# Weighted tokens in three split products, index keys in the opening stage, a ring of ten

### What does this kernel compute?

```python
u = rms_norm(x, norm_gain)
q_sb,k_sb,v_sb,z_sb, q_sa,k_sa,v_sa,z_sa, q_ix,k_ix,w_ix, g_sb,g_sa = split(u @ w_in)
# stick-breaking branch, 8 heads of 128, strictly causal
z = q_sb @ k_sb.T * scale;  after = reversed exclusive cumsum of log_sigmoid(-z)
o_sb = exp(log_sigmoid(z) + after) @ v_sb
# sparse branch: 16 index heads of 64 choose 128 keys for each query
score = sum_h relu(q_ix . k_ix) * w_ix;  top = top_k(score, 128)
o_sa = softmax(q_sa @ k_sa.T * scale - slope * distance, over top) @ v_sa
y_b = (o_b * silu(z_b)) @ w_branch_b          # b = sb, sa
h = x + (sigmoid(g_sb) * y_sb + sigmoid(g_sa) * y_sa) @ w_out
return rms_norm(h, final_norm_gain)
```

### What was edited?

- `weighted_step` takes each product as three float32r products: high half of the tokens by high half of the weights, high by low, low by high. ScalarE makes the high halves (a copy to float32r), VectorE the low ones (a subtraction). The high half of the tokens lies where `xt` was and is made as the sa scores finish with it; the low half is written over `xs`. The weights' halves are made as they leave PSUM.
- The index keys and index weights, with their slot, move from behind the sb scores to the opening stage, between the slots of q_sb; the tokens are all turned before the first of these. q_ix is turned ahead of the last sb score step. The index dots go with the last four slots of q_sa.
- The own tokens are read once (`x_res`, 512 KB, kept to the end for the residual); before there were two reads of `x_own`, and `x_res` behind v_sa.
- The ring has 10 slots, before 11.

```diff
-RAW_RING = 11
+RAW_RING = 10
-STREAM = [("x", kt) for kt in range(QT)] + [("q_sb", s) for s in range(8)]
+STREAM = [("x", kt) for kt in range(QT)] + [("q_sb", 0), ("kix", 0)] + [("q_sb", s) for s in range(1, 8)]
+TOKENS_AFTER = {3: 0, 5: 1, 7: 2}
     if k == 0:
-        STREAM.append(("kix", 0))
         STREAM += [("q_sa", s) for s in range(8)]
+    xn_hi, xn_lo = at("xn_hi", [QT, D_MODEL], R, tok), at("xn_lo", [QT, D_MODEL], R, tok + 32 * K)
+    xres = at("xres", [2, BANK], F, region(4 * K))
-    a_sb = at("a_sb", [SCORES], F, at_sb)
+    a_sb_hi, a_sb_lo = at("a_sb_hi", [SCORES], R, at_sb), at("a_sb_lo", [SCORES], R, at_sb + 5 * K)
-    a_sa = at("a_sa", [SCORES], F, idx)
+    a_sa_hi, a_sa_lo = at("a_sa_hi", [SCORES], R, idx), at("a_sa_lo", [SCORES], R, idx + 5 * K)
@@ SyncE, GpSimd
-            sp.dma_start(xo[0:OWN, :], x_own).then_inc(xown_loaded, 16)
+            sp.dma_start(xres[:, :, :].rearrange("p c n -> p (c n)"), x_res).then_inc(xres_loaded, 16)
             used(pool, ("v_sa", 7))
-            pool.dma_start(xres[:, :, :].rearrange("p c n -> p (c n)"), x_res).then_inc(xres_loaded, 16)
@@ ScalarE
+            def turned_weights_hi(kt, k):
+                act.wait_ge(a_turned, QT * k + kt + 1)
+                w = TURNED_ROWS[kt]
+                A((a_sb_hi, a_sa_hi)[k][:, KEYS_AT[kt]:KEYS_AT[kt] + w], turned_bank(kt, k)[:, 0:w], ACT.Copy
+                  ).then_inc(a_hi_ready, 1)
+            def tokens_hi(kt):
+                act.wait_ge(z_step, KT + QT * (kt + 1))
+                A(xn_hi[:, kt, :], xs[:, kt, :], ACT.Copy).then_inc(xn_hi_ready, 1)
-            act.dma_start(xo[OWN:P, :], x_own).then_inc(xdup_loaded, 16)
+            turned_tokens_lower(3)
+            index_halves()
+            index_keys_hi()
             sums_out("q_sb")
-            turned_tokens_lower(3)
...
             sums_out("q_sa")
+            turned_weights_hi(0, 0)
+            turned_weights_hi(1, 0)
             query_out("q_sa", 1)
+            turned_weights_hi(2, 0)
+            turned_weights_hi(3, 0)
...
+                if s in TOKENS_AFTER:
+                    tokens_hi(TOKENS_AFTER[s])
+            tokens_hi(3)
             weighted_out(0, 0)
             soft_exponents()
...
+                if 3 <= s < 7:
+                    turned_weights_hi(s - 3, 1)
@@ VectorE
             def turned_weights(kt, k):
-                dve.wait_ge(a_turned, QT * k + kt + 1)
-                w = TURNED_ROWS[kt]
-                V.tensor_copy((a_sb, a_sa)[k][:, KEYS_AT[kt]:KEYS_AT[kt] + w], turned_bank(kt, k)[:, 0:w]
-                              ).then_inc(a_ready, 1)
+                dve.wait_ge(a_hi_ready, QT * k + kt + 1)
+                hi, lo = ((a_sb_hi, a_sb_lo), (a_sa_hi, a_sa_lo))[k]
+                c = slice(KEYS_AT[kt], KEYS_AT[kt] + TURNED_ROWS[kt])
+                V.tensor_tensor(lo[:, c], turned_bank(kt, k)[:, 0:TURNED_ROWS[kt]], hi[:, c].bitcast(F), ALU.subtract
+                                ).then_inc(a_ready, 1)
+            def tokens_lo(kt):
+                dve.wait_ge(xn_hi_ready, kt + 1)
+                V.tensor_tensor(xn_lo[:, kt, :], xs[:, kt, :], xn_hi[:, kt, :].bitcast(F), ALU.subtract
+                                ).then_inc(xn_lo_ready, 1)
...
             turned_tokens_upper(3)
+            index_gain()
+            index_keys_lo()
+            index_weights()
...
-            index_gain()
+            index_queries_lo()
             for part in range(3):
                 log_weights(part)
-            index_queries_lo()
-            index_keys_lo()
-            index_weights()
...
             picked()
+            for kt in range(4):
+                tokens_lo(kt)
             row_maxima()
@@ TensorE
+                hi, lo = ((a_sb_hi, a_sb_lo), (a_sa_hi, a_sa_lo))[k]
                 for kt in range(QT):
-                    m = mm(STEP[d % 2][:, P * kt:SEQ], xs[:, kt, P * d:P * d + P],
-                           (a_sb, a_sa)[k][:, KEYS_AT[kt]:KEYS_AT[kt] + TURNED_ROWS[kt]], start=kt == 0, stop=kt == QT - 1)
+                    if t == 0:
+                        pe.wait_ge(xn_lo_ready, kt + 1)
+                    o = STEP[d % 2][:, P * kt:SEQ]
+                    c, r = slice(P * d, P * d + P), slice(KEYS_AT[kt], KEYS_AT[kt] + TURNED_ROWS[kt])
+                    mm(o, xn_hi[:, kt, c], hi[:, r], start=kt == 0)
+                    mm(o, xn_hi[:, kt, c], lo[:, r])
+                    m = mm(o, xn_lo[:, kt, c], hi[:, r], stop=kt == QT - 1)
...
             for kt in range(QT):
                 turn_tokens(kt)
-                dense("q_sb", 2 * kt)
-                dense("q_sb", 2 * kt + 1)
+            dense("q_sb", 0)
+            index_keys()
+            dense("q_sb", 1)
+            index_keys_total()
+            dense("q_sb", 2)
+            index_weights()
+            for s in range(3, 8):
+                dense("q_sb", s)
             turn("q_sb")
...
                 score_step(14, key)
+                if key == "k_sb":
+                    turn("q_ix")
                 score_step(15, key)
...
-            turn("q_ix")
-            index_keys()
-            dense("q_sa", 0)
-            index_keys_total()
-            index_weights()
-            for s in range(1, 5):
+            for s in range(4):
                 dense("q_sa", s)
-                index_dots(2 * s - 2)
-                index_dots(2 * s - 1)
-            dense("q_sa", 5)
+            for s in range(4, 8):
+                index_dots(2 * s - 8)
+                index_dots(2 * s - 7)
+                dense("q_sa", s)
             index_total()
-            for s in range(6, 8):
-                dense("q_sa", s)
```

More of the change, by code:

```diff
@@ L94, in build @@
     x_all = given("x_all", (QT, P, D_MODEL))
-    x_own = given("x_own", (OWN, D_MODEL))
     x_res = given("x_res", (P, UNIT))
@@ L115, in build @@
     xt, xs = at("xt", [KT, SEQ], F, tok), at("xs", [QT, D_MODEL], F, tok + 32 * K)
-    xres, fgain = at("xres", [2, BANK], F, tok), at("fgain", [2, BANK], F, tok + 4 * K)
+    xn_hi, xn_lo = at("xn_hi", [QT, D_MODEL], R, tok), at("xn_lo", [QT, D_MODEL], R, tok + 32 * K)
+    xres = at("xres", [2, BANK], F, region(4 * K))
+    fgain = at("fgain", [2, BANK], F, tok + 4 * K)
     h, hg = at("h", [2, BANK], F, tok + 8 * K), at("hg", [2, BANK], F, tok + 12 * K)
@@ L130, in build @@
     ut = at("ut", [KT, OWN], F, region(4 * K))
-    at_sb = region(8 * K)
+    at_sb = region(10 * K)
     expand_f, dist_f = at("expand_f", [QT, P], F, at_sb), at("dist_f", [SEQ], F, at_sb + 2 * K)
     kpos_i, kpos = at("kpos_i", [SEQ], I, at_sb + 4 * K), at("kpos", [SEQ], F, at_sb + 6 * K)
-    a_sb = at("a_sb", [SCORES], F, at_sb)
+    a_sb_hi, a_sb_lo = at("a_sb_hi", [SCORES], R, at_sb), at("a_sb_lo", [SCORES], R, at_sb + 5 * K)
     silu = at("silu", [2, BANK], F, region(4 * K))
@@ L137, in build @@
     sig, mixed = at("sig", [4, BANK], F, sig_reg), at("mixed", [2, BANK], F, sig_reg + 8 * K)
-    xo = at("xo", [D_MODEL], F, sig_reg)
     eb, p_sb = at("eb", [SCORES], F, sig_reg), at("p_sb", [SCORES], F, sig_reg + 5 * K)
@@ L198, in build @@
     slot_used = sem("slot_used")
-    xown_loaded, xdup_loaded, gain_loaded, rows_loaded = sem("xown_loaded"), sem("xdup_loaded"), sem("gain_loaded"), sem("rows_loaded")
+    gain_loaded, rows_loaded = sem("gain_loaded"), sem("rows_loaded")
     xres_loaded, fgain_loaded, y_stored = sem("xres_loaded"), sem("fgain_loaded"), sem("y_stored")
@@ L203, in build @@
     squared, var_step, rooted = sem("squared"), sem("var_step"), sem("rooted")
-    own_turned, ut_ready = sem("own_turned"), sem("ut_ready")
+    own_turned, ut_ready, own_total = sem("own_turned"), sem("ut_ready"), sem("own_total")
     x_loaded = [sem(f"x_loaded{i}") for i in range(QT)]
@@ L212, in build @@
     sb_e, sb_v, sb_w = sem("sb_e"), sem("sb_v"), sem("sb_w")
-    a_turned, a_ready = sem("a_turned"), sem("a_ready")
+    a_turned, a_hi_ready, a_ready = sem("a_turned"), sem("a_hi_ready"), sem("a_ready")
+    xn_hi_ready, xn_lo_ready = sem("xn_hi_ready"), sem("xn_lo_ready")
     kix_gained, kix_halves, kix_half_ready = sem("kix_gained"), sem("kix_halves"), sem("kix_half_ready")
@@ L440, in _ @@
             act.dma_start(gain[:, :], gain_in).then_inc(gain_loaded, 16)
-            act.dma_start(xo[OWN:P, :], x_own).then_inc(xdup_loaded, 16)
             act.dma_start(rows[:, :], rows_in).then_inc(rows_loaded, 16)
             nc.scalar.preload_act_table_set("sqrt_and_others")
-            act.wait_ge(xown_loaded, 16)
-            act.wait_ge(xdup_loaded, 16)
-            A(junk_x[:, :], xo[:, :], ACT.Square, accum_out=ss[:, OWN_COL:OWN_COL + 1]).then_inc(squared, 1)
+            act.wait_ge(xres_loaded, 16)
+            A(junk_x[:, 0:UNIT], xres[:, :, :].rearrange("p c n -> p (c n)"), ACT.Square, accum_out=ss[:, OWN_COL:OWN_COL + 1]).then_inc(squared, 1)
             act.wait_ge(var_step, 1)
@@ L476, in _ @@
             sums_out("q_ix")
+            index_queries_hi()
             nc.scalar.preload_act_table_set("natural_log_exp_and_others")
```

(28 more changed lines are left out.)

### Where does the old version spend its time?

One profiled execution on the slowest core, in us unless ns is written; L12 is line 12 of the kernel. 1 busy time (PEld: TensorE's weight loads), 2 busy tenths in 40 slices (PEclk: granted clock), 3 DMA queues, 4 the chain that ended last, 5 costly groups with the idle time before them and its releaser, 6 DMA issues.

```text
span 492.3 us, 6423 instructions; the slowest of 8 cores (488.8 to 492.3 us)
## 1 busy us (share of the span) xinstructions
PE 445.2 (90%) x2478; PEld 233.2 (47%) x2478; DVE 75.9 (15%) x156; ACT 111.1 (23%) x181; POOL 6.2 (1%) x17
## 2 busy tenths in 40 slices
PE   1289699999999999999999999999999999899663
PEld 1234255445545434555555546665566566432111
DVE  1534000000000634880000020000000000111012
ACT  1721332222224531213213131212122121101000
POOL 3000000000000000000000000000000000100000
PEclk9999999999999999999999999999999999999998
DMA  7999999999999999999999967778897897899991
GB/s 181 350 340 337 348 348 345 331 332 333 341 341 345 345 339 331 342 348 333 343 345 339 334 238 256 258 247 264 268 321 268 261 304 249 277 282 348 345 319 49
DMA packets 21373, 150.51 MB, mean 306 GB/s; under 512 B 2656, under 2 KB 2656, under 8 KB 3296
## 3 DMA queue, kind: packets, MB, share of 16 engines
q1 hardware_dynamic: 20672, 148.51, 89.2%
q0 software_dynamic: 304, 1.05, 0.8%
q10 hardware_dynamic: 368, 0.53, 0.5%
HBM read 149.56 MB, written 0.52 MB: 305 GB/s over the span
## 4 chain that ended last, share of the span: by engine, by line
PE 73%; DMA 19%; SPq 4%; DVE 1%; issue 1%; ACT 0%; DVEq 0%; ACTq 0%
PE banks L766 69%; DMA raw<-weights 19%; SPq L275 4%; PE banks L835 2%; PE banks L852 1%; SPq L266 1%; PE banks L804 0%; DVE acc L623 0%; PE banks L938 0%; PE banks L873 0%; PE banks L895 0%; ACT junk_h L438 0%; DVE h L686 0%; DVE o_sa L666 0%; ACT relu L410 0%
## 5 line engine op out<-in xcount | busy, mean ns | idle before, releaser
L766 PE MATMUL banks<-raw,ut 128*64 128x512 f32 (+1 forms) x608 | 139.1, 589 | 5.6 <-DMA raw<-weights 5.5
L766 PEld LDWEIGHTS banks<-raw,ut 128*64 128x64 f32 x608 | 41.1, 139 | 72.7 <-issue 70.8
L766 PE MATMUL banks<-xt,qp 128*128 128x512 f32 (+3 forms) x256 | 73.3, 440 | 0.0
L766 PEld LDWEIGHTS banks<-xt,qp 128*128 128x128 f32 x256 | 42.3, 190 | 31.6 <-issue 22.3
L423 ACT ACTIVATE au<-banks,gain 128x512 f32<-128x512 f32 x32 | 22.0, 687 | 111.6 <-PE banks L766 111.6
L766 PE MATMUL banks<-raw,mix 128*64 128x512 f32 x128 | 30.3, 599 | 10.9 <-DMA raw<-weights 10.9
L766 PE MATMUL banks<-a_sa,xs 128*128 128x512 f32 (+3 forms) x128 | 36.6, 439 | 0.0
L766 PE MATMUL banks<-a_sb,xs 128*128 128x512 f32 (+3 forms) x128 | 36.2, 436 | 0.0
L351 ACT ACTIVATE qp<-banks,gain 128x512 f32<-128x512 f32 x32 | 20.2, 684 | 66.2 <-PE banks L835 66.2
L766 PEld LDWEIGHTS banks<-raw,au 128*64 128x64 f32 x512 | 29.1, 137 | 9.4 <-issue 9.4
L363 ACT ACTIVATE mapped<-banks 128x512 f32<-128x512 f32 x32 | 19.1, 597 | 63.0 <-PE banks L766 63.0
(11 more groups left out here) (128 smaller groups left out, 202.1 us busy)
## 6 DMA issues: line engine op xcount, KB each, us to landing
raw<-weights SPq DMA_DIRECT2D x136, 1024.0 KB, 20.5
xs<-x_all SPq DMA_DIRECT2D x4, 1024.0 KB, 14.5
raw<-w_kix SPq DMA_DIRECT2D x1, 640.0 KB, 30.6
xo<-x_own SPq DMA_DIRECT2D x1, 512.0 KB, 6.5
xo<-x_own ACTq DMA_DIRECT2D x1, 512.0 KB, 9.9
xres<-x_res POOLq DMA_DIRECT2D x1, 512.0 KB, 10.8
fgain<-fgain_in POOLq DMA_DIRECT2D x2, 256.0 KB, 16.5
y<-hg SPq DMA_DIRECT2D x2, 256.0 KB, 2.2
```

Of the source, the lines that this page charges most:

```text
L766: return nc.tensor.matmul(out, a, b, start=start, stop=stop, skip_group_check=True)
```

### What were the times without the change?

| | before |
|---|---|
| median of 3 timed runs (lowest to highest) | 515.13 us (494.78 to 517.06) |
| the profiled execution, its time / its span | 493.88 / 492.3 us |
| PE busy | 445.2 us, 90% |
| PE weight load busy | 233.2 us, 47% |
| VectorE (DVE) / ScalarE (ACT) busy | 75.9 / 111.1 us |
| transfers | 150.51 MB, mean 306 GB/s |
| chain that ended last | PE 73%, DMA 19%, SyncE's queue 4% |

### Faster or slower?

The edit saved 3.4% of the run time.

The changed kernel is faster: the ratio to the kernel before is 0.9664, with a 95% interval of 0.9622 to 0.9705. A second measurement gave 0.9696 (0.9668 to 0.9724), so the change is worth 3.0 to 3.4%, some 15 to 17 us.

The account below looks back on a forecast made before the run. It took TensorE to bound the weighted stage and the weights' stream what follows. Terms: -12 (split products) - 8 (index keys) - 1.7 (residual) + 2 (copies, index chain) + 3 (ring) = -17, from 493.9 to 477 us, range 466 to 495.

Parts of the forecast that it names:

- The weighted stage is bound by TensorE: Weighted stage: PE busy throughout, transfers at a share of 0.71; work taken from PE before about 430 us ends the kernel earlier.
- A weighted step goes from 2.13 us to 1.76: Weighted stage: three split products in place of full ones make each step cheaper, 12 us over 32 steps.
- The failed step: Weighted step's split products: 1.60 us by columns alone, estimated 1.76 because the weight load for 128 columns outlasts its stream.
- the strongest way to no gain: Weighted stage: 12 loads a step, each some 60 ns exposed; step 2.3 us, stage 6 us longer, kernel near 496 us.
- The index keys leave the stage behind the sb scores: Behind the first scores: of 9 us the transfers allow about 8; the opening's PE gets up to 2 us longer.
- The halves' copies and the tighter index chain: Copies making the halves, and the index chain: together they may cost 2 us.
- A ring of ten: Transfer-bound tail: entered one slot shorter, which gives 3 us back at 319 GB/s.
- The residual's transfer leaves the tail: Tail: without the residual's transfer there, 1.7 us are gained.

### Why was the prediction right, and where its terms were off?

The forecast was 477 us, and the changed kernel took 477.9 to 478.9 us in two measurements. The outcome has two main causes of about equal size. Cheaper products took the weighted stage from 131.2 to 123.2 us, and moving the index keys into the opening, where TensorE had been waiting for transfers, took the phase of the index and q_sa from 50.8 to 41.0 us. Full products put back alone cost 1.6% of the time, and the index phase put back alone 1.6%, 8 us each.

- **The weighted stage is bound by TensorE, and time taken there ends the kernel earlier.** Right. PE was busy for 131.16 of 131.2 us while the transfers had a share of 0.80; now it is 123.19 of 123.2 at 0.87. With the full products back alone the kernel took 488.2 to 489.2 us and the stage 131.2 us again.
- **A weighted step goes from 2.13 us to 1.76, 12 us over 32 steps.** The mechanism was right and the size too large by nearly half. An iteration with two steps lost 0.53 us, so a step 0.27, the stage 8.0 us, and all 32 steps some 8.5. The failed step is the price of a split product: the prediction added 0.16 us for loads to the 1.60 us that the columns take at 2.4 GHz. The timelines show what they take. Two steps before and two after, each up to the next kind of product:

```profile
296.37 4.58 PE L766 MATMUL banks<-a_sb,xs 128*128 128x512 f32 x16
300.88 1.94 PE L766 MATMUL banks<-raw,ut 128*64 128x512 f32 x8
...
295.62 0.50 PE L796 MATMUL banks<-a_sb_hi,xn_hi 128*128 128x512 f32 x1
...
299.60 1.94 PE L796 MATMUL banks<-raw,ut 128*64 128x512 f32 x8
```

  That is 4.51 us for two steps before, 2.26 each, and 3.98 after, 1.99 each. One of the new steps in full (granted clock 1.00):

```profile
305.57 0.45 PE L796 MATMUL banks<-a_sb_hi,xn_hi 128*128 128x512 f32 x1
305.86 0.39 PE L796 MATMUL banks<-a_sb_lo,xn_hi 128*128 128x512 f32 x1
306.08 0.39 PE L796 MATMUL banks<-a_sb_hi,xn_lo 128*128 128x512 f32 x1
306.31 0.34 PE L796 MATMUL banks<-a_sb_hi,xn_hi 128*128 128x384 f32 x1
306.49 0.35 PE L796 MATMUL banks<-a_sb_lo,xn_hi 128*128 128x384 f32 x1
306.67 0.34 PE L796 MATMUL banks<-a_sb_hi,xn_lo 128*128 128x384 f32 x1
306.85 0.28 PE L796 MATMUL banks<-a_sb_hi,xn_hi 128*128 128x256 f32 x1
306.97 0.28 PE L796 MATMUL banks<-a_sb_lo,xn_hi 128*128 128x256 f32 x1
307.09 0.28 PE L796 MATMUL banks<-a_sb_hi,xn_lo 128*128 128x256 f32 x1
307.21 0.22 PE L796 MATMUL banks<-a_sb_hi,xn_hi 128*128 128x128 f32 x1
307.27 0.27 PE L796 MATMUL banks<-a_sb_lo,xn_hi 128*128 128x128 f32 x1
307.38 0.28 PE L796 MATMUL banks<-a_sb_hi,xn_lo 128*128 128x128 f32 x1
307.58 1.94 PE L796 MATMUL banks<-raw,ut 128*64 128x512 f32 x8
```

  The second column is the duration of one, pipeline included; the price is the difference of two starts. A product of 512 columns costs 0.22 to 0.29 us, of 384 0.18, of 256 0.12, of 128 0.06 to 0.2, and the twelve 2.01 us in this step. By columns these twelve would take 1.60 us; 0.2 of the 0.4 us above that fall on the three products of 128 columns, and as much on the nine longer ones, each more than the whole 0.16 us that was added. The step before was priced low as well, 2.13 us for a measured 2.26, so the prediction was short by 0.13 us there and by 0.23 on the new step. The Trainium skill, "TensorE: Matmul & The Clock Gate", section "Back-to-back issue gap", has about 216 ns between products of 512 columns taken by themselves and 131 in a stream of load and product pairs; the trace's 0.22 to 0.29 us agree with the first and not with the second.
- **If the loads of split products are not hidden, a step takes 2.3 us and the gain is lost** (the strongest way to no gain). It did not happen, but over 40% of the way was gone: the estimate was 1.76 us, this case 2.3, the measurement 1.99. Loads rose from 233.2 to 247.5 us busy. PE stayed without a recorded gap, but part of what a product costs above its columns can be load time; no run separates the two.
- **The index keys leave the stage behind the sb scores, where the transfers allow about 8 of 9 us; the opening pays up to 2.** Right in the net, with a limit that was not there. The stage gained 9.8 us and the opening paid 0.9. The opening could take the 10 us of products because PE had been waiting for transfers there: in the first 150 us it waited 8.4 us for slots on the median core before, and 0.0 after. The slowest core before (us in total, times, longest):

```profile
PE banks L766 <- DMA raw<-weights: 7.9, 6, 2.9
```

  So q_sb is finished 7 us later than before (56.7 against 49.6 us on the median core), and the last sb map's turn comes only 0.9 us later. In the index phase the transfers run at a share of 0.99 with 339 GB/s, yet no product there waits for a slot, before or after: the stock in the ring covers it. A share near 1 says that the queue is full, not that the transfers set the pace. With the phase put back alone the kernel took 487.5 to 489.5 us.
- **The halves' copies and the tighter index chain may cost 2 us.** Hardly. At the step into the outputs PE waits 0.3 us for ScalarE where it had not waited before; the stretch still took 20.4 us against 20.7, as its first two weighted steps are 0.5 us cheaper. VectorE and ScalarE work 9 and 10 us more in all. In the index chain three short waits show (0.7, 0.3 and 0.9 us, the first on a relu, the others on score sums), against 1.0 and 0.3 before, and they are inside the 41.0 us.
- **A ring of ten gives 3 us back.** Right: the kernel before with ten slots and nothing else took 3.1 us more, and the stretch from the weighted stage to the last landing grew from 54.3 to 58.0 us.
- **The residual's transfer leaves the tail: 1.7 us.** Right in size: put back, it cost 1.2 us on SyncE's queue and about 2 on GpSimd's.

The terms' errors offset each other: 4 us too much for the split products, 3 too little for the index phase with its costs. That the sum fitted within 2 us is partly luck.

On why three products for one can pay: the Trainium skill, "FP8 and Floating Point Precision", section "TensorE Precision Notes", counts four passes for a full float32 product. The trace agrees, as a full product is two instructions of about 0.83 ns a column, two columns' time at 2.4 GHz each. Three passes in place of four would be 25% less; measured was 12% (2.26 to 1.99 us), as the twelve split products take 0.39 us more than their columns and the eight instructions of a full step only 0.12.

### What carries over to other kernels?

Price a product by the distance between starts in a stretch where such products follow each other, not by columns over clock: here three passes in place of four, 25% on paper, gave 12%. Work that PE does while it waits for transfers is nearly free (10 us of products moved into the opening lengthened it by 0.9 us here), and work taken from a stretch where it never waits counts in full, even if the transfer queue looks full there; ask whether any product waits for a slot. In a tail that transfers bound, price a slot of the ring as one slot's transfer time: here 1 MB, 3 us.

### What was not expected of the hardware?

- A float32r product costs about 0.43 ns a column between 256 and 512 columns (0.23 us less 0.12, over 256), and at 128 columns the price no longer falls in step: 0.06 us for the first, 0.11 for the next.
- The first product of 512 columns of a step starts the following one 0.29 us later when it comes behind the 128-column products of another step, and 0.31 to 0.34 us later behind transposes or output products, not 0.23; this comes 32 times in the kernel.
- A load of 128 columns took 0.19 us for float32r and 0.19 for float32: the reduced-precision format does not load faster here.
